# Six load slots instead of three for the first layer's conditioning pieces, two of them in a part of the normalised tokens that is not yet in use

## The diff under test

`ringH` gets six slots: the four slots of the FFN ring (three before), and two new ones, each of four rows of `h` in the columns of tile 1, with DMA semaphores of their own. A piece goes to slot number (its number) modulo 6, so the last two pieces of group 2 lie in the new slots; the norm of tile 1, which writes these columns, now waits for the readers of the new slots. `SLK` goes from 6.0 to 2.0. A new slot has three dimensions, so the load and the matmuls view it as 4 x 512. With the values in the file `NH, NHS = 4, 2`, `PN = 0` and `LATE = 1`.

```diff
--- before.py
+++ after.py
@@ -133,7 +133,7 @@
 FIRST = {"exp": "exp", "tanh": "exp", "gelu": "gelu", "sqrt": "sqrt", "ln": "lnexp"}
 LAT = 0.2
 SWP = 12.0
-SLK, URG = 6.0, 2.0
+SLK, URG = 2.0, 2.0
 PN = 0
 OSP, OSP1 = 6, 8
 XCM = 1
@@ -149,6 +149,7 @@
 PB = 1.2
 NP1, NSEG, NSET, NPR, NPB = 2, 1, 3, 1, 1
 CSL = 2.0
+NH, NHS = 4, 2
 TABLE_US = 1.28
 DMA_RATE = 285e3
 
@@ -348,7 +349,8 @@
     ringF = Ring(P, [("rf%d" % i, A["ringF"][:, i, :], Res()) for i in range(4)])
     ringM = Ring(P, slotsM)
     ringG = Ring(P, [("rg%d" % i, MS[:, 2 * i:2 * i + 2, :].rearrange("p a b -> p (a b)"), Res()) for i in range(4)] + ringF.slots)
-    ringH = Ring(P, ringF.slots[0:3])
+    HS = [("hs%d" % i, h[:, 4 * i:4 * i + 4, TT:2 * TT], Res()) for i in range(2)]
+    ringH = Ring(P, ringF.slots[0:NH] + HS[0:NHS])
     ringT = Ring(P, [("rt%d" % i, tff[:, i, :].bitcast(BF16), TFF[i]) for i in (1, 2, 3)] + ringM.slots)
     rot = {"n": 0, "t": 0, "s": 0}
 
@@ -400,13 +402,13 @@
         last = 3 if part else KC - 1
 
         def desc(slot):
-            if part:
-                return slot, A["d_modc"][G - 2, kc]
-            return slot, A["d_modw"][l, kc * 128:(kc + 1) * 128, G * 2048:(G + 1) * 2048]
+            src = A["d_modc"][G - 2, kc] if part else A["d_modw"][l, kc * 128:(kc + 1) * 128, G * 2048:(G + 1) * 2048]
+            return slot, src.rearrange("p (a n) -> p a n", n=512) if len(slot.shape) == 3 else src
         wv, wres = ring.load(desc, 1 << 20, prio=prio, slack=SLK if l == 0 and G > 0 else 0.0)
         P.group([(lambda e, blk=blk: e.matmul(banks[7][32 * blk:32 * blk + 32, :],
                                               lhsT=condT[:, 2 * kc + blk // 2 if part else kc, :],
-                                              rhs=wv[:, blk * 512:(blk + 1) * 512], start=(kc == 0), stop=(kc == last)))
+                                              rhs=wv[:, blk, :] if len(wv.shape) == 3 else wv[:, blk * 512:(blk + 1) * 512],
+                                              start=(kc == 0), stop=(kc == last)))
                  for blk in range(4)], rd=[wres, CONST], wr=[BANK[7]], dur=0.6, prio=0)
         if l == 0 and G == 1 and kc == 0:
             P.lastmm = P.tasks[-1]
@@ -1094,7 +1096,7 @@
     if PN:
         norm_pool(1, BM)
     else:
-        norm_tile(0, 0, 1, BM, extra=sq0 if LATE else ())
+        norm_tile(0, 0, 1, BM, extra=(sq0 if LATE else []) + snapshot([sl[2] for sl in HS]))
     P.prio = 0.5
     out_proj(0, "d_lru_w_out", (0,), BF, ringT, wprio=1.5, sp=OSP)
     norm_tile(0, 1, 0, BF)
@@ -1164,7 +1166,7 @@
         kept=snapshot([MSR[(m, tl)] for m in range(KC) for tl in range(2)]))
     return youts + [A["_st"]]
 
-DNAMES = (["rf%d" % i for i in range(4)] + ["rm%d" % i for i in range(3)] + ["setup"] + ["xs%d" % i for i in range(4)] + ["xq%d" % i for i in range(8)] + ["wl%d" % i for i in range(10)]
+DNAMES = (["rf%d" % i for i in range(4)] + ["rm%d" % i for i in range(3)] + ["setup"] + ["xs%d" % i for i in range(4)] + ["xq%d" % i for i in range(8)] + ["wl%d" % i for i in range(10)] + ["hs0", "hs1"]
           + ["rg%d" % i for i in range(4)] + ["gw0", "gw1", "rt1", "rt2", "rt3"] + ["kx%d" % i for i in range(7)]
           + ["kxs", "kgs", "stout", "binv", "wv0", "wv1", "wv2", "wv3", "su0", "su1", "su2", "ys0", "ys1"])
 _INFO = {}
```

## The computation

```python
def adaln(cond, w, b):                    # cond (n, D) -> (n, 6, D)
    m = jax.nn.silu(cond) @ w + b
    return m.reshape(cond.shape[0], N_MOD, D_MODEL)

for i in range(DEPTH):                    # x: xp with c_ctx, xs with c
    h = rmsnorm(x, norm_mix[i]) * (1.0 + m[:, 1]) + m[:, 0]
    x = x + m[:, 2] * mixer(h)            # i == 0: rglru_mixer, i == 1: chunk_mlp_mixer
    h = rmsnorm(x, norm_ffn[i]) * (1.0 + m[:, 4]) + m[:, 3]
    x = x + m[:, 5] * ((silu(h @ w_gate) * (h @ w_up)) @ w_down)
y = rmsnorm(x, final_norm)
```

## Where the time went without the edit

| | before |
|---|---|
| time, median of 3 (us) | 1543.08 (1542.4 to 1546.83) |
| profiled execution: its time, its span (us) | 1553.29, 1551.7 |
| PE busy | 1419.1 us, 91% |
| DVE, ACT, POOL busy | 58%, 42%, 15% |
| chain that ended last, PE | 80% |
| chain, DMA `ringF<-modw` | 3% |
| DMA queue of the weights | 43776 packets, 133.32 MB, 52.2% of 16 engines |

### One profiled run, no edit

How to read it: one execution, slowest core, us unless ns; L and a number is a source line. 1 busy time by engine, 2 the same in 40 slices (tenths; PEclk the granted TensorE clock), 3 DMA queues, 4 the chain that set the end, 5 groups by cost and what they waited for, 6 DMA issues and landing times.

```text
span 1551.7 us, 19180 instructions; the slowest of 8 cores (1532.4 to 1551.7 us)
## 1 busy us (share of the span) xinstructions
PE 1419.1 (91%) x6479; PEld 633.6 (41%) x6608; DVE 906.2 (58%) x1316; ACT 650.8 (42%) x866; POOL 225.2 (15%) x377
## 2 busy tenths in 40 slices
PE   2856998679999999999999999999999999999997
PEld 0312333234444344444444444444444444344444
DVE  1577567265868846537873364628856437744446
ACT  2596788357888625442113132632025013301023
POOL 6011003115431210011101100011110001111000
PEclk9968787789999999999999999999999999999999
DMA  9988157759653692554635664342342535984402
GB/s 177 172 162 133 34 94 175 112 84 146 101 82 59 111 215 44 86 82 82 111 61 86 112 108 80 71 76 48 54 73 34 91 61 85 188 149 84 72 1 109
DMA packets 48643, 151.51 MB, mean 98 GB/s; under 512 B 5410, under 2 KB 8994, under 8 KB 48036
## 3 DMA queue, kind: packets, MB, share of 16 engines
q0 software_dynamic: 43776, 133.32, 52.2%
q1 hardware_dynamic: 4772, 16.96, 3.5%
HBM read 270.94 MB, written 8.42 MB: 180 GB/s over the span
## 4 chain that ended last, share of the span: by engine, by line
PE 80%; DMA 7%; issue 4%; ACT 4%; DVE 4%; POOL 0%; DVEq 0%; ACTq 0%; POOLq 0%
PE pb L110 80%; DMA ringF<-modw 3%; DMA ringF<-ffn_u 2%; ACT h L105 1%; DMA ringF<-ffn_d 1%; ACT reg L105 1%; ACT L105 1%; DMA x_fm<-xin 1%; DVE tmpn L112 1%; DVE x_fm L112 1%; DVE FS L116 1%; DMA tff<-lru_w_out 0%; ACT FS L105 0%; DMA ringM<-lru_in 0%; DMA ringM<-lru_w_out 0%
## 5 line engine op out<-in xcount | busy, mean ns | idle before, releaser
L110 PE MATMUL pb<-h,ringF 128*128 128x512 bf16 x2566 | 592.7, 385 | 18.3 <-ACT h L105 9.4
L110 PEld LDWEIGHTS pb<-h,ringF 128*128 128x128 bf16 x2624 | 257.8, 99 | 333.3 <-issue 48.0
L112 DVE SCALAR_TENSOR_TENSOR x_fm<-pb,modT,x_fm 128x512 f32<-128x512 f32 (+1 forms) x264 | 192.7, 733 | 194.2 <-PE pb L110 189.3
L110 PE MATMUL pb<-FS,ringF 128*128 128x512 bf16 x1282 | 295.5, 385 | 7.0 <-DMA ringF<-ffn_d 2.8
L105 ACT ACTIVATE tff<-pb 128x512 f32<-128x512 f32 x176 | 104.8, 595 | 392.7 <-PE pb L110 392.4
L112 DVE SCALAR_TENSOR_TENSOR tff<-tff,pb 128x512 f32<-128x512 f32 x176 | 120.3, 684 | 168.7 <-ACT tff L105 168.7
L110 PEld LDWEIGHTS pb<-FS,ringF 128*128 128x128 bf16 x1312 | 128.9, 99 | 164.2 <-issue 23.6
L116 DVE TENSOR_TENSOR FS<-tff,pb 128x512 bf16<-128x512 f32 x176 | 120.4, 685 | 72.8 <-PE pb L110 70.2
L105 ACT ACTIVATE h<-x_fm 128x1024 bf16<-128x1024 f32 (+2 forms) x86 | 84.1, 994 | 141.7 <-DVE x_fm L112 134.0
L105 ACT ACT_TABLE_LOAD x84 | 107.8, 1283 | 81.2 <-PE pb L110 73.8
L110 PE MATMUL pb<-h,ringM 128*128 128x512 bf16 x538 | 125.6, 385 | 7.7 <-DMA ringM<-lru_in 3.9
(11 more groups left out here) (142 smaller groups left out, 1175.8 us busy)
## 6 DMA issues: line engine op xcount, KB each, us to landing
ringF<-ffn_g POOLq DMA_DIRECT2D x45, 512.0 KB, 5.8
ringF<-ffn_u POOLq DMA_DIRECT2D x45, 512.0 KB, 7.0
ringF<-modw POOLq DMA_DIRECT2D x36, 512.0 KB, 8.3
ringF<-ffn_d POOLq DMA_DIRECT2D x36, 512.0 KB, 7.0
x_fm<-xin SPq DMA_DIRECT2D x4, 2048.0 KB, 12.2
yout<-x_fm SPq DMA_DIRECT2D x12, 512.0 KB, 10.2
ringM<-lru_in POOLq DMA_DIRECT2D x20, 256.0 KB, 5.4
ringM<-lru_w_out POOLq DMA_DIRECT2D x19, 256.0 KB, 4.9
```

Of the source, the lines that this page charges most:

```text
L110: "matmul": lambda e, a, k: e.matmul(*a, **k),
L112: "scalar_tensor_tensor": lambda e, a, k: e.scalar_tensor_tensor(*a, **k),
```

## Forecast, written ahead of the run

It took ScalarE to bound the kernel up to 125 us, then a VectorE, PE and ScalarE chain to 168 us. Terms of 2 to 3 and 1 to 2 us summed to 3 to 5 us: 1538.5 us, range 1529 to 1548.

## On the chip

The kernel needs nearly the same time, 0.2% less.

| | before | after |
|---|---|---|
| time, median of 20 runs each (us) | 1543.5 | 1539.97 |
| ratio to before, 95% interval | | 0.998 (0.9971 to 0.9988) |
| profiled execution: its time, its span (us) | 1553.29, 1551.7 | 1542.58, 1541.0 |
| a second series, on the chip of the last four experiments: median (us), ratio | 1547.21 | 1541.99, 0.9968 (0.9956 to 0.9979) |

The kernel became 0.2% faster, 1.9 to 4.5 us by the interval (1543.5 x 0.0012 and x 0.0029). Some executions of either kernel ran in a slower state with a lower granted clock; the medians are over all runs, the ratios are over the others alone. The 10.7 us between the two profiled spans are not the size of the change: a second profile of the kernel before had a span of 1544.8 us.

The account below looks back on a forecast made before the run.

Parts of the forecast that it names:

- the largest term summed: Group 2's tail leaves the chain: 2 to 3 of 3.35 us ScalarE idles before the FFN norm's last square.
- That ScalarE bounds the part up to 125 us: From about 76 to 125 us ScalarE sets the time: 48.55 us busy of 49, with PE at 26.63.
- small matmuls in PE's gaps cost nothing: Up to 125 us conditioning pieces run in PE's gaps; PE's 2.13 us wait for one costs ScalarE nothing.
- the second group of pieces would end before 125 us: Group 2, whose transposes ended it at 145.10 us amid the output projection, should end before 125 us.
- The second term: Before tile 1's statistics ScalarE idles 4.52 us, held up behind pieces on PE; 1 to 2 us saved.
- The small addition for a PE that is kept busier: From 125 to 168 us: a little more gain if PE, granted 0.82 to 0.85 of its clock, is kept busier.
- an earlier first group buys little: Output projection: no bank finishes before the last recurrence channels, for which PE waits 4.48 us to 137.98.
- The strongest way to the other side: Tile 1's norm waits for group 2's last two pieces, PE and ScalarE stall: about 1549 us; slower by over 0.3%: 0.18.
- Stalls on late transfers inside the part that ScalarE fills: Up to 125 us, fixed lists on PE and ScalarE: 2 to 4 stalls of the 2.13 us kind, about 1549 us.

Follow-up runs that it names:

- the last four experiments: Changed kernel again, 1541.99 us; it with squares ahead of the roots, 1548.92; it with group 2's end also in the projection, 1544.42; old kernel, squares behind the roots, 1559.03.

## Looking back

### Why the prediction was right in size and wrong in its cause

The change made the kernel 0.2% faster (1543.5 to 1539.97 us, ratio 0.998, 0.9971 to 0.9988), and 0.32% in a second series. The prediction said 1538.5 us, 3 to 5 us less, and gave a gain of over 0.3% the best chance (0.46); the 0.2% lies within 0.3%, for which it had 0.36. The main cause that the runs show is another than the one it summed: the two new slots lie in the columns of `h` that tile 1's squares write, so the squares (3.90 us on ScalarE) have to wait, and the last square roots of tile 0's LRU, on which the output projection hangs, go ahead of them. The roots came 3.4 us earlier (126.51 to 123.10 us). With the end of the second group of conditioning pieces (a copy, transposes, small VectorE operations) held in the output projection in both kernels, the squares behind the roots gave a ratio of 0.9957 and ahead of them 0.9982: 0.25%, some 3.9 us, from two chips. Putting the squares alone back ahead of the roots took the gain away: 1548.92 us, against 1541.99 us for the changed and 1547.21 us for the old kernel on the same chip; but in that run that copy also holds up VectorE for 7.53 us, so it overstates the squares. The order of this stage is not the whole gain: with the squares and the group's end both put where they stood before the kernel still took 1544.42 us, so that 2.8 of the 5.2 us on that chip have a cause that stays open.

That 3 to 5 us came out is in part luck: the largest term summed was no gain, and a gain that was not summed took its place.

- That ScalarE bounds the part up to 125 us was right: 48.55 us busy of 49 before and 48.35 after. From that the prediction concluded that small matmuls in PE's gaps cost nothing. It did not ask what the order on the full engine was, and that is where the gain lay: 3.9 us of work that nobody needed yet stood ahead of 2 us that the whole stage waited for.
- That the second group of pieces would end before 125 us was wrong. Its last small matmuls ran at 127.31 us and its transposes at 132.42 us, against 145.10 us before.
- The failed step is the main term: that the end of this group leaves the projection and so gives 2 to 3 us. Held back into the projection, with the rest of the change kept, the kernel took 1540.16 us at a ratio of 0.9957 (0.9943 to 0.997), no slower. With the squares ahead of the roots, the end out of the projection cost 4.5 us (1548.92 against 1544.42 us). Out of the projection, the end stands among the last scans of the LRU on VectorE and delays the last product by 2.1 us (136.6 against 134.5 us). What it costs in the projection is small: with the squares ahead of the roots and the end in it, the second part of the projection took 10.9 us, against 10.2 us in the changed kernel. The 3.35 us of idle time before the last FFN square, released by an operation of this group, was a wait whose name was right and whose price was not.
- The second term, 1 to 2 us of the 4.52 us that ScalarE idled before tile 1's statistics, did not come: it idles 3.00 us before the squares and 2.83 us behind them, 5.83 us in all. It idles because it is no longer doing the squares too early.
- The small addition for a PE that is kept busier and gets more of its clock was right in kind. Before, PE had idled 4.48 us when the projection's second part began, and the first six matmuls took 2.72 us at a granted clock of 0.50, the lower level; in the changed kernel it had idled 2.27 us, and they took 1.46 us at 1.00, the upper level. The second part became 1.8 us shorter (12.0 to 10.2 us), and these six matmuls alone are 1.3 us.
- That an earlier first group buys little was not tried by itself.
- The strongest way to the other side was that tile 1's norm has to wait for the last two pieces. The wait came (3.00 us before the squares), and by it the squares let the roots go ahead: tile 1's norm had time, the roots had not. Stalls on late transfers inside the part that ScalarE fills, which were to give about 1549 us, did not come: PE's longest wait for a landing there, 2.13 us, went.
- What the stage gained was mostly carried to the end: tile 1's LRU began 4.0 us earlier (155.2 to 151.2 us), the token loads that follow it 2.7 us (238.8 to 236.1 us), tile 1's FFN statistics 4.1 us (293.3 to 289.2 us), medians of eight cores; a second profile of the changed kernel has 3.0, 1.6 and 2.6 us. That this is not a matter of course the other runs show. The six slots with the old delay had nearly the same stage (LRU at 152.7 us) and ended at a ratio of 1.001: the last step of tile 1's LRU and tile 2's squares came to stand behind a PE wait of 14.32 us for the first piece of layer 1, and tile 1's FFN statistics began at 298.0 us. The smaller delay alone ended at 1.0037, with the squares ahead of the roots and the group's end among the scans, and tile 1's LRU at 157.9 us. Neither part of the change is a gain without the other.

What stays open: with both the squares and the group's end put back, the ratio was still 0.9982 (0.9966 to 0.9997). That rest, 0.03 to 0.34%, lies in the loads, the small matmuls that left the projection, or the later lists; no run separates them. The one profile of that kernel does not show where it is made: tile 1's FFN statistics begin at 293.2 us, as in the old kernel (293.3 us), and that execution took 1546.47 us, 2 us above its median. What the squares alone are worth at the end is therefore an estimate: the 3.9 us come from two chips, and putting the squares behind the roots in the old kernel brought the last product 3.6 us forward (138.6 to 135.0 us) but cost 0.8% at the end (ratio 1.0082), as the lists behind were ordered anew.

### What to carry to other kernels

When a slot is laid into a buffer that is not yet in use, the first writer of that buffer now waits, and the wait orders that writer's engine: look at what it goes behind, and what goes ahead. On an engine that is full, ask first whether what stands ahead of the critical work is needed yet; on one with gaps, a wait that ends last is a price only if nothing else would have ended there. And where lists are fixed ahead, a stage that got faster has to be followed to the next long wait: here nearly the same stage gain ended at 0.998 and at 1.001.

### What was not expected of the hardware

The granted clock of TensorE in one stretch differs between two executions of the same kernel with the same work. The kernel before, core 4, windows of the first and of the second profile (stretch, length, PE, PEld, DVE, ACT, POOL busy, clock, DMA share, GB/s):

```profile
165.00:210.00 45.00, 42.29 (x155) 17.03 (x159) 23.54 (x39) 36.46 (x46) 2.65 (x5) 0.79 0.30 53
```

```profile
165.00:200.00 35.00, 32.28 (x150) 14.05 (x149) 21.00 (x35) 33.94 (x43) 2.11 (x4) 1.00 0.38 60
```

In the first it lies between the two levels of 1.2 and 2.4 GHz, in the second at the upper one. Per microsecond PE did 3.4 matmuls in the one (155 / 45) and 4.3 in the other (150 / 35), and looks busier in the slower one (42.29 of 45 against 32.28 of 35). Two single profiles would have shown a gain of 10 us, most of which is not the change's.

The first piece of layer 1, 512 KB, took 17.8 us to land in the kernel after, in a window with two token loads of 2 MB and five other weight loads that took 17 to 18 us too, where the median of such a piece is 8.5 us; PE waited for it 14.8 us. The DMA view of 236 to 264 us (KB each, median us to landing):

```profile
x_fm<-xin SPq DMA_DIRECT2D x2, 2048.0 KB, 16.4
ringF<-ffn_g POOLq DMA_DIRECT2D x2, 512.0 KB, 17.2
ringM<-lru_w_out POOLq DMA_DIRECT2D x2, 256.0 KB, 18.1
ringF<-ffn_u POOLq DMA_DIRECT2D x1, 512.0 KB, 18.0
ringF<-modw POOLq DMA_DIRECT2D x1, 512.0 KB, 17.8
```

A change of ScalarE's table cost 1.28 us here and nothing beside it: the load at 121.81 us follows an activation that ends at 121.78 us, and the root behind it begins at 123.10 us. The Trainium skill, page "ScalarE: Activation LUTs", section "What ACT_TABLE_LOAD costs", gives 1283 ns and about 1380 ns of a drain beside it; the first agrees with the rows, of the second they show nothing.
